# Feed-forward tails of a macaron encoder step: the third token tile's first step before the second tile's steps

## The chip, the cores and the metric

The kernel runs on one core of a Trainium2 chip. The metric is device time in microseconds, the median of several executions. The profiled execution is one of its own; its span runs from the first to the last instruction that the profile shows.

## The reference

The reference is one inference step of a two-layer trunk over 384 tokens (256 of a prompt, 128 of eight running streams), with a width of 1024, in float32. Each layer is a feed-forward block, a token mixer and a second feed-forward block, each between two norms:

```python
def swiglu_ffn(x, w_gate, w_up, w_down):
    return (jax.nn.silu(x @ w_gate) * (x @ w_up)) @ w_down

h = swiglu_ffn(rms_norm(x, norm_pre[i, 0]), ffn_w_gate[i, 0], ffn_w_up[i, 0], ffn_w_down[i, 0])
x = x + 0.5 * rms_norm(h, norm_post[i, 0])
```

The mixer of layer 0 is gated linear attention (GLA), that of layer 1 a spatial gating unit (SGU). So there are six blocks in a row: ffn, GLA, ffn, ffn, SGU, ffn. The hidden width of the feed-forward is 4096. Between two blocks, y of the old block must be normed and added to x, and the new x normed again, before the new block can multiply it.

## The kernel before

**Tiles.** The 384 tokens are three tiles of 128 (t = 0, 1, 2). A weight arrives in chunks of 128 x 2048 numbers (1 MB) in one of two raw buffers. ACT rounds it to its high part (`round_chunk`, L505, tile whi) and DVE subtracts to get the low part (`split_chunk`, L828, tile wlo); whi and wlo have four slots (NSLOT). Each product is made of three, high by high, high by low and low by high, so every step counts three matmuls of 128 x 128 by 128 x 512 for each piece of 128 rows and 512 columns.

**The order on an engine is written out by hand.** Each engine runs its own list of instructions in order and waits on semaphores. A chunk's slot is free when the step named for it in `freed` (L345) is done; `round_chunk(n)` waits for that.

**The tail of a block** (`tail`, L1478) multiplies the last chunks of the down projection: three in a feed-forward block, four in GLA, three in the SGU (TAIL_OF, L51). A step (t, c) multiplies tile t by chunk c: two k pieces by two halves of the output by three products, 12 matmuls (`down_step`, L1461). Before the tail the sums of all tiles are built chunk by chunk; in the tail they are finished tile by tile, so that tile 0's y is complete while tiles 1 and 2 are still multiplied. In a feed-forward tail the order is (0,0), (0,1), (0,2), (1,0), (1,1), (1,2), (2,0), (2,1), (2,2). In GLA's tail (2,0) stands ahead of (1,0) already. The last step of a tile counts up y_mm; the last step that reads chunk 0 or chunk 1 counts up tail_mm, which frees that chunk's slot.

**The boundary.** ACT (`boundary`, L570), DVE (L928) and POOL (L1263) norm the tiles while TensorE finishes the tail. For one tile: ACT squares y (L518), DVE multiplies it by the gain (L842) and sums the mean (L840), POOL takes the power (L1261), DVE makes new x (L854), ACT squares it (L530), DVE means (L847), POOL takes the power, DVE norms into z (L870). TensorE transposes z into banks 6 and 7 (`turn_x`, L1378, matmuls at L1390), ACT rounds the transposed x (`hi_x`, L550) and DVE takes the low part (`lo_x`, L891). The same engines round and split the next block's chunks in between. ACT's list, with n0 for the next block's first chunk, is

```python
round_chunk(n0); square_y(b, 0); square_x(b, 0); square_y(b, 1)
hi_x(b, 0); round_chunk(n0 + 1); square_x(b, 1); round_chunk(n0 + 2)
square_y(b, 2); hi_x(b, 1); round_chunk(n0 + 3); square_x(b, 2)
```

and DVE's has `lo_x(b, 0)`, `split_chunk(n0 + 1)`, `mean_of_x(b, 1)`, `norm_x(b, 1)`, `scale_y(b, 2)`, `lo_x(b, 1)`, `new_x(b, 2)`, `split_chunk(n0 + 2)` in this order (`new_x(b, 1)` stands right ahead of them).

**The head** of the next block (`head`, L1438) multiplies the normed x by its first four chunks, in groups of 24 matmuls (`rows_group`, L1393) in the order HEAD_ORDER (L281). `turn_x(b, 1)` stands in the middle of its first group, after 12 matmuls, and `turn_x(b, 2)` 6 matmuls into its third. `turn_x(b, 0)` stands in the tail ahead (L1495). SP's load of chunk n waits for the split of chunk n - 2 (`load`, L351).

Of the kernel before, what the change touches and what calls it, by code (L numbers as in the profile page):

```python
# [16 lines left out]
NSLOT = 4  # L17
# [5 lines left out]
def build_trunk(nc, a, outs, plan):  # L23
# [55 lines left out]
    with ExitStack() as ctx:  # L79
# [228 lines left out]
        def split_done(n):  # L308
            return w_lo, n - 1
# [1063 lines left out]
        def _(pe):  # L1373
# [4 lines left out]
            def turn_x(b, t):  # L1378
                for h in range(2):
                    if (b, t, h) == (0, 0, 1):  # L1380
                        pe.wait_ge(z_first, 1)
                    else:
                        pe.wait_ge(xn_done, 6 * b + 2 * t + h + 1)
                    if b == 0 and t > 0:
                        pe.wait_ge((cols_low, cols_high)[h], 4 * t)
                    elif t > 0:
                        pe.wait_ge(x_lo, x_at(b, t - 1, h))
                    for k in range(4):
                        at = h * BANK + k * P
                        mm = pe.transpose(banks[6 + h][:, k * P:(k + 1) * P], z[:, t % 2, at:at + P], ident)  # L1390
                    mm.then_inc(xt_mm, 1)
# [69 lines left out]
            def down_step(n, k2, t, hi, lo, start, stop):  # L1461
                done = []
                for h in range(2):
                    w_hi_part, w_lo_part = w_part(n, k2, half(h), D)
                    out = banks[2 * t + h][:, :]
                    pe.matmul(out, hi[:, tokens(t)], w_hi_part, start=start, stop=False)  # L1466
                    pe.matmul(out, hi[:, tokens(t)], w_lo_part, start=False, stop=False)  # L1467
                    done.append(pe.matmul(out, lo[:, tokens(t)], w_hi_part, start=False, stop=stop))  # L1468
                return done
# [8 lines left out]
            def tail(b, tiles, first, before=lambda t, c: None):  # L1478
                count = TAIL_OF[plan[b][0]]
                n = chunk0[b + 1] - count  # L1480
                early = [(2, 0)] if count == NSLOT else []
                order = [(0, c) for c in range(count)] + early + [(1, c) for c in range(count)]
                order += [(2, c) for c in range(len(early), count)]
                for t, c in order:
                    before(t, c)
                    pe.wait_ge(*split_done(n + c))
                    for k2 in range(2):
                        final = c == count - 1 and k2 == 1
                        done = down_step(n + c, k2, t, *tiles[2 * c + k2], first and c == k2 == 0, final)
                        if final:  # L1490
                            for mm in done:
                                mm.then_inc(y_mm, 1)
                        elif k2 == 1 and (t, c) == max(order, key=lambda s: (s[1] == c, order.index(s))):
                            done[-1].then_inc(tail_mm, 1)
                        if (t, c, k2) == (NT - 1, len(early), len(early)) and b + 1 < LAST:  # L1495
                            turn_x(b + 1, 0)
# [6 lines left out]
            for b, (kind, layer, which) in enumerate(plan):  # L1503
                n0, f = chunk0[b], ffn_no[b]
                head(b)
                if kind == "ffn":
                    def h_tiles(i):
                        return [(hhi[:, (2 * i + k2) % 8, :], hlo[:, (2 * i + k2) % 8, :]) for k2 in range(2)]

                    for c in range(1, FC):  # L1510
                        for t in range(NT):
                            if t < 2 and c > 1:
                                pe.wait_ge(rows_prod, ALL * f + NT * (c - 1) + t + 2)
                            if t == 2:
                                pe.wait_ge(rows_silu, ALL * f + NT * c + 1)
                            rows_group(b, n0 + gate_chunk(c), t, banks[6 + t % 2][:, :], fresh=False).then_inc(g_mm, 1)
                        for t in range(NT):
                            if t < 2:
                                pe.wait_ge(rows_silu, ALL * f + NT * c + t + 2)
                            else:  # L1520
                                pe.wait_ge(rows_prod, ALL * f + NT * c + 1)
                            rows_group(b, n0 + gate_chunk(c) + 2, t, banks[7 - t % 2][:, :], fresh=False).then_inc(u_mm, 1)
                        pe.wait_ge(h_lo, ALL * f + NT * c)
                        for i in (2 * c - 2, 2 * c - 1):
                            if i < FB - 3:
                                down(n0 + down_chunk(i), h_tiles(i), i == 0)

                    def before_ffn(t, c):
                        if c == 1:
                            pe.wait_ge(h_lo, ALL * f + NT * (FC - 1) + t + 1)  # L1530

                    tail(b, h_tiles(FB - 3) + h_tiles(FB - 2) + h_tiles(FB - 1), False, before_ffn)
                if kind == "gla":
# [139 lines left out]
                    def before_gla(t, c):  # L1673
# [4 lines left out]
                        if (t, c) == (1, 0):  # L1678
                            pe.wait_ge(dec_done, dec_batch * HEADS)

                    tail(b, [(ohi[:, i, :], olo[:, i, :]) for i in range(HEADS * VT)], True, before_gla)
                if kind == "sgu":
                    for blk in range(2, VB):
# [44 lines left out]
                    def before_sgu(t, c):  # L1728
                        if t == 0:
                            pe.wait_ge(u_lo, min(2 * (UB - 2 + c), 2 * UB - 1))  # L1730
                            if c == 2:
                                pe.wait_ge(u_lo_last, 1)

                    tail(b, u_tiles(UB - 3) + u_tiles(UB - 2) + u_tiles(UB - 1), False, before_sgu)


# [48 lines left out]
```

## Time and profile before

| what | us |
|---|---|
| median of 3 runs | 2086.33 (2086.09 to 2086.54) |
| the profiled execution | 2086.31 |
| its span | 2084.2 |
| TensorE busy, products | 2074.9 |
| TensorE busy, weight loads | 1738.4 |
| DVE busy | 965.1 |
| ACT busy | 711.9 |
| POOL busy | 156.6 |

PE is TensorE's products, PEld its weight loads, which run beside the products. Shares of busy time are averages over the span. A busy PE is not proof of a PE without pauses, since its ends are modelled: pauses are read from the list of waits and from the starts in the timeline. Times in the timeline are from the span's start.

### The profile page before, as it was taken

How to read it: one execution, taken by the hardware profiler on the slowest of the kernel's cores; microseconds unless marked ns; L12 is line 12 of the kernel's file. 1: busy time of each engine (PE TensorE's matmuls, PEld its weight loads, DVE VectorE, ACT ScalarE, POOL GpSimd, SP SyncE). 2: the span in 40 equal slices, each digit the busy share in tenths (PEclk: the TensorE clock that was granted, in tenths of full speed). 3: DMA queues.
4: the chain of work that ended last, by engine and by line, in shares of the span. 5: the costliest groups of instructions: out<-in, count | busy, mean ns of one | idle time of the engine just before them, and what ended most of it. 6: DMA issues, size and time to landing. Idle time of an engine off the chain costs nothing.

```text
span 2084.2 us, 23626 instructions
## 1 busy us (share of the span) xinstructions
PE 2074.9 (100%) x9688; PEld 1738.4 (83%) x9688; DVE 965.1 (46%) x984; ACT 711.9 (34%) x790; POOL 156.6 (8%) x159
## 2 busy tenths in 40 slices
PE   9999999999999999999999999999999999999998
PEld 7888888898788888888888888888999888888887
DVE  6433344636654444436443343465644464433334
ACT  5322322454333322224322233343333343322232
POOL 0000000002200000000000000010544400000000
PEclk9999999999999999999999999999999999999999
DMA  6554444464445444435444444444434335444442
GB/s 206 170 174 136 136 138 156 125 196 147 146 123 191 136 145 151 155 121 162 140 161 140 142 159 153 157 144 153 164 119 134 136 105 168 148 150 161 137 136 86
DMA packets 188608, 307.90 MB, mean 148 GB/s; under 512 B 16419, under 2 KB 88355, under 8 KB 188374
## 3 DMA queue, kind: packets, MB, share of 16 engines
q1 hardware_dynamic: 181926, 291.68, 42.6%
q0 software_dynamic: 4016, 13.67, 2.1%
q8 instruction: 77, 1.26, 0.2%
q10 hardware_dynamic: 2560, 1.05, 0.2%
q14 instruction: 29, 0.24, 0.0%
HBM read 273.31 MB, written 7.86 MB: 135 GB/s over the span
## 4 chain that ended last, share of the span: by engine, by line
PE 98%; DMA 1%; issue 1%; POOL 0%; DVE 0%; ACT 0%; DVEq 0%; POOLq 0%; ACTq 0%
PE bank L1407 19%; PE bank L1406 19%; PE bank L1405 19%; PE bank L1466 10%; PE bank L1467 10%; PE bank L1468 10%; PE bank L1456 2%; PE bank L1458 2%; PE bank L1457 2%; PE bank L1704 1%; PE bank L1390 1%; DMA gla_state_sample<-s_sb 1%; PE bank L1417 0%; PE bank L1555 0%; PE bank L1556 0%
## 5 line engine op out<-in xcount | busy, mean ns | idle before, releaser
L828 DVE TENSOR_TENSOR wlo_sb<-raw_sb,whi_sb 128x2048 fp32r<-128x2048 f32 x243 | 550.6, 2276 | 530.4 <-ACT whi_sb L505 530.3
L1405 PE MATMUL bank<-whi_sb,xhi_sb 128*128 128x512 f32 x1704 | 663.8, 390 | 0.0
L1407 PE MATMUL bank<-whi_sb,xlo_sb 128*128 128x512 f32 x1704 | 663.0, 389 | 0.0
L1406 PE MATMUL bank<-wlo_sb,xhi_sb 128*128 128x512 f32 x1704 | 662.9, 389 | 0.0
L505 ACT ACTIVATE whi_sb<-raw_sb 128x2048 fp32r<-128x2048 f32 x243 | 456.7, 1905 | 542.2 <-PE bank L1407 355.4
L1407 PEld LDWEIGHTS bank<-whi_sb,xlo_sb 128*128 128x128 f32 x1704 | 319.9, 188 | 66.3
L1406 PEld LDWEIGHTS bank<-wlo_sb,xhi_sb 128*128 128x128 f32 x1704 | 319.9, 188 | 66.0
L1405 PEld LDWEIGHTS bank<-whi_sb,xhi_sb 128*128 128x128 f32 x1704 | 319.9, 188 | 66.0
L1466 PE MATMUL bank<-whi_sb,hhi_sb 128*128 128x512 f32 x768 | 299.0, 389 | 0.0
L1468 PE MATMUL bank<-whi_sb,hlo_sb 128*128 128x512 f32 x768 | 298.8, 389 | 0.0
L1467 PE MATMUL bank<-wlo_sb,hhi_sb 128*128 128x512 f32 x768 | 298.8, 389 | 0.0
L1468 PEld LDWEIGHTS bank<-whi_sb,hlo_sb 128*128 128x128 f32 x768 | 144.2, 188 | 29.9
L1466 PEld LDWEIGHTS bank<-whi_sb,hhi_sb 128*128 128x128 f32 x768 | 144.2, 188 | 29.8
L1467 PEld LDWEIGHTS bank<-wlo_sb,hhi_sb 128*128 128x128 f32 x768 | 144.2, 188 | 29.8
L1019 DVE TENSOR_TENSOR hlo_sb<-moved_sb,hhi_sb 128x512 fp32r<-128x512 f32 x96 | 60.9, 686 | 224.8 <-ACT hhi_sb L648 224.8
L904 DVE TENSOR_TENSOR rows_g_sb<-bank,rows_g_sb 128x512 f32<-128x512 f32 x96 | 66.3, 691 | 196.7 <-PE bank L1407 196.7
L637 ACT ACTIVATE rows_g_sb<-bank 128x512 f32<-128x512 f32 x84 | 50.0, 595 | 263.9 <-PE bank L1407 263.5
L648 ACT ACTIVATE hhi_sb<-moved_sb 128x512 fp32r<-128x512 f32 x96 | 54.0, 623 | 238.5 <-DMA moved_sb<-turned_sb 238.3
L1261 POOL TENSOR_TENSOR rstd_y_sb<-mean_y_sb,minus_half_sb 128x1 f32<-128x1 f32 x18 | 9.9, 548 | 1538.4 <-DVE mean_y_sb L840 1538.4
L1456 PE MATMUL bank<-xhi_sb,whi_sb 128*128 128x384 f32 x256 | 86.1, 336 | 0.0
L1458 PE MATMUL bank<-xhi_sb,wlo_sb 128*128 128x384 f32 x256 | 85.7, 335 | 0.0
L1457 PE MATMUL bank<-xlo_sb,whi_sb 128*128 128x384 f32 x256 | 85.6, 334 | 0.0
(167 smaller groups left out, 1423.6 us busy)
## 6 DMA issues: line engine op xcount, KB each, us to landing
raw_sb<-ffn_w_up SPq DMA_DIRECT2D x64, 1024.0 KB, 5.6
raw_sb<-ffn_w_down SPq DMA_DIRECT2D x64, 1024.0 KB, 4.9
raw_sb<-ffn_w_gate SPq DMA_DIRECT2D x62, 1024.0 KB, 5.3
raw_sb<-sgu_w_in SPq DMA_DIRECT2D x24, 1024.0 KB, 5.0
moved_sb<-turned_sb SPq DMA_DIRECT2D x448, 48.0 KB, 2.0
raw_sb<-sgu_w_out SPq DMA_DIRECT2D x12, 1024.0 KB, 4.9
raw_sb<-gla_w_in SPq DMA_DIRECT2D x11, 1024.0 KB, 5.2
raw_sb<-gla_w_out SPq DMA_DIRECT2D x4, 1024.0 KB, 5.6
```

The costliest lines, as they stand in the source:

```text
L505: act.activation(whi[:, n % NSLOT, filled(n)], raw[:, n % NRAW, filled(n)], ACT.Copy).then_inc(w_hi, 1)
L828: dve.tensor_tensor(wlo[:, n % NSLOT, filled(n)], raw[:, n % NRAW, filled(n)], whi[:, n % NSLOT, filled(n)].bitcast(F32), ALU.subtract).th ...
L904: dve.tensor_tensor(rows_g[:, t, :], bank[:, :], rows_g[:, t, :], ALU.mult).then_inc(rows_prod, 1)
L1405: pe.matmul(out, xhi[:, k, tokens(t)], w_hi_part, start=k == 0, stop=False)
L1406: pe.matmul(out, xhi[:, k, tokens(t)], w_lo_part, start=False, stop=False)
L1407: mm = pe.matmul(out, xlo[:, k, tokens(t)], w_hi_part, start=False, stop=k == DK - 1)
L1456: pe.matmul(out, w_hi_part, xhi[:, k, :], start=k == 0, stop=False)
L1457: pe.matmul(out, w_hi_part, xlo[:, k, :], start=False, stop=False)
L1458: mm = pe.matmul(out, w_lo_part, xhi[:, k, :], start=False, stop=k == DK - 1)
L1466: pe.matmul(out, hi[:, tokens(t)], w_hi_part, start=start, stop=False)
L1467: pe.matmul(out, hi[:, tokens(t)], w_lo_part, start=False, stop=False)
L1468: done.append(pe.matmul(out, lo[:, tokens(t)], w_hi_part, start=False, stop=stop))
```

## The change

In the tails of the feed-forward blocks too, step (2,0) is issued ahead of (1,0). The SGU's tail stays as it is, and so does GLA's.

```diff
             def tail(b, tiles, first, before=lambda t, c: None):
                 count = TAIL_OF[plan[b][0]]
                 n = chunk0[b + 1] - count
-                early = [(2, 0)] if count == NSLOT else []
+                early = [(2, 0)] if plan[b][0] != "sgu" else []
                 order = [(0, c) for c in range(count)] + early + [(1, c) for c in range(count)]
                 order += [(2, c) for c in range(len(early), count)]
```

The new order of a feed-forward tail is (0,0), (0,1), (0,2), (2,0), (1,0), (1,1), (1,2), (2,1), (2,2). Two other things are worked out from `early` and `order` in the same function, in lines that the diff doesn't touch. The last step that reads chunk 0 is now (1,0), so tail_mm counts up there. And `turn_x(b + 1, 0)`, whose place is given by `(t, c, k2) == (NT - 1, len(early), len(early))`, moves from the middle of step (2,0) to the end of step (2,1).

## Rows read from the trace of the kernel before

**Rows 1.** The page: busy time, chain that ended last, DMA issues
```profile
PE 2074.9 (100%) x9688; PEld 1738.4 (83%) x9688; DVE 965.1 (46%) x984; ACT 711.9 (34%) x790; POOL 156.6 (8%) x159
...
PE 98%; DMA 1%; issue 1%; POOL 0%; DVE 0%; ACT 0%; DVEq 0%; POOLq 0%; ACTq 0%
...
raw_sb<-ffn_w_up SPq DMA_DIRECT2D x64, 1024.0 KB, 5.6
```

**Rows 2.** TensorE's waits, all: line, waited for, us in total, times, longest
```profile
PE bank L1500 <- DVE whi_sb L1004: 2.0, 1, 2.0
PE bank L1626 <- POOL q_pair_sb L1305: 0.5, 2, 0.3
PE bank L1390 <- DVE z_sb L961: 0.4, 1, 0.4
```

**Rows 3.** Timeline of PE, boundary of blocks 2 and 3: start, us, what, count
```profile
962.83 1.04 PE L1390 MATMUL bank<-consts_sb,z_sb 128*128 128x128 f32 x8
...
970.52 0.39 PE L1405 MATMUL bank<-whi_sb,xhi_sb 128*128 128x512 f32 x1
...
973.25 1.03 PE L1390 MATMUL bank<-consts_sb,z_sb 128*128 128x128 f32 x8
974.04 0.48 PE L1405 MATMUL bank<-whi_sb,xhi_sb 128*128 128x512 f32 x1
```

**Rows 4.** Busy by stretch (tail of block 2, GLA): engines, PEclk, DMA share, GB/s
```profile
945.16:970.52 25.36, 25.36 (x117) 21.09 (x116) 16.83 (x22) 14.84 (x25) 2.16 (x4) 1.00 0.39 126
440.00:560.00 120.00, 119.46 (x823) 103.76 (x822) 69.34 (x108) 56.17 (x95) 23.64 (x26) 1.00 0.49 163
```

**Rows 5.** Timeline of ACT at the same boundary
```profile
956.23 0.64 ACT L530 ACTIVATE z_sb<-x_sb 128x512 f32<-128x512 f32 x1 [1.93 <-DVE x_sb L854]
...
963.47 1.09 ACT L550 ACTIVATE xhi_sb<-bank 128x512 fp32r<-128x512 f32 x2 [1.01 <-PE bank L1390]
965.34 1.92 ACT L505 ACTIVATE whi_sb<-raw_sb 128x2048 fp32r<-128x2048 f32 x1 [0.79 <-PE bank L1468]
...
973.89 1.09 ACT L550 ACTIVATE xhi_sb<-bank 128x512 fp32r<-128x512 f32 x2 [2.25 <-PE bank L1390]
974.86 1.92 ACT L505 ACTIVATE whi_sb<-raw_sb 128x2048 fp32r<-128x2048 f32 x1
```

**Rows 6.** Timeline of DVE at the same boundary
```profile
955.44 1.41 DVE L854 SCALAR_TENSOR_TENSOR x_sb<-z_sb,rstd_y_sb,x_sb 128x512 f32<-128x512 f32 x2
...
958.57 1.41 DVE L870 SCALAR_TENSOR_TENSOR z_sb<-x_sb,rstd_x_sb,g_pre_sb 128x512 f32<-128x512 f32 x2 [0.71 <-POOL rstd_x_sb L1261]
...
963.35 1.42 DVE L854 SCALAR_TENSOR_TENSOR x_sb<-z_sb,rstd_y_sb,x_sb 128x512 f32<-128x512 f32 x2
...
967.29 2.29 DVE L828 TENSOR_TENSOR wlo_sb<-raw_sb,whi_sb 128x2048 fp32r<-128x2048 f32 x1 [1.32 <-ACT whi_sb L505]
...
970.37 1.41 DVE L870 SCALAR_TENSOR_TENSOR z_sb<-x_sb,rstd_x_sb,g_pre_sb 128x512 f32<-128x512 f32 x2 [0.66 <-POOL rstd_x_sb L1261]
```

**Rows 7.** Timeline of PE near the start of the kernel
```profile
1.99 5.06 PE L1500 MATMUL bank<-whi_sb 128*128 128x512 f32 x11 [1.99 <-DVE whi_sb L1004]
...
20.39 1.09 PE L1390 MATMUL bank<-consts_sb,z_sb 128*128 128x128 f32 x8
21.24 0.48 PE L1430 MATMUL bank<-whi_sb,xhi_sb 128*128 128x512 f32 x1
```

**Rows 8.** Timeline at the boundary behind GLA, PE and DVE
```profile
569.80 1.04 PE L1390 MATMUL bank<-consts_sb,z_sb 128*128 128x128 f32 x8
...
576.43 1.41 DVE L870 SCALAR_TENSOR_TENSOR z_sb<-x_sb,rstd_x_sb,g_pre_sb 128x512 f32<-128x512 f32 x2 [0.66 <-POOL rstd_x_sb L1261]
...
578.87 1.04 PE L1390 MATMUL bank<-consts_sb,z_sb 128*128 128x128 f32 x8
```

**Rows 9.** Timeline of PE, boundary of blocks 0 and 1
```profile
397.20 1.03 PE L1390 MATMUL bank<-consts_sb,z_sb 128*128 128x128 f32 x8
```

**Rows 10.** Timeline of ACT in the last block's tail
```profile
2069.19 0.60 ACT L518 ACTIVATE junk_sb<-bank 128x512 f32<-128x512 f32 x1 [6.69 <-PE bank L1468]
```

## The prediction, with its working

> **What bounds the kernel now.** Read the page's busy shares and the chain first: TensorE is busy for 2074.9 of 2084.2 us, and 98% of the chain that ended last is TensorE [rows 1]. So a microsecond is gained only where TensorE pauses, and lost wherever it is made to pause. The list of TensorE's waits comes next, since busy time of pipelined products can hide a pause: three entries of 2.9 us together, at the start and in the GLA stage, none of them in a feed-forward tail [rows 2]. The starts in the timeline agree: around a boundary of two feed-forward blocks a product starts every 0.227 us (12 from 970.52 to 973.25) and all that stands between products there is the eight transposes of the normalised x, 0.79 us to the next product and a further 0.09 us behind it (962.83 to 970.52 is 7.69, which is 30 products or 6.81, and 0.88) [rows 3]. The granted clock is 1.00 in the tail (the full level, 2.4 GHz) [rows 4]. The tails therefore have nothing to give back. The question is only whether the new order makes TensorE wait.
>
> **What moves.** A step of a tail is 12 products, 2.73 us. A feed-forward tail has nine: tile 0's three, tile 1's, tile 2's. With the change tile 2's first step is fourth. Work and operands are the same. No DMA is issued by the step, so no load moves with it. Four things move in the four feed-forward tails.
>
> 1. Tile 2's first step, earlier by 8.2 us. It needs chunk 0, which tile 0's first step has used, and halves of h from the group before. No wait.
>
> 2. Tile 1's steps, later by 2.73 us. Its y is then complete two steps ahead of the tail's end, not three. New x of tile 1 was under way on DVE at 963.35 for 1.42 us [rows 6]; that becomes 966.08, done at 967.5. The next thing on DVE, the low part of tile 0's x, can't begin before ACT has rounded its first half, at some 968.1 by the chain below. So this costs nothing; without those 0.6 us of cover each 0.1 us would add as much to the pause below. Tile 1's wait for the last h gets 2.73 us more room, which is worth nothing, as no wait stands there [rows 2].
>
> 3. The release of chunk 0's slot of whi/wlo, earlier by 5.4 us (behind tile 1's first step, not tile 2's). Its user is the rounding of the next block's second chunk on ACT. Before, this waited 0.79 us for that release [rows 5]. But in ACT's order it stands behind the rounding of tile 0's transposed x, which waits for the transposes. So what counts is the fourth.
>
> 4. The transposes of the next block's tile 0 (turn_x). The condition at L1495 is (t, c, k2) == (NT-1, len(early), len(early)). With len(early) = 0 it fires in the middle of step (2,0), 2.5 steps ahead of the end; with len(early) = 1 it fires at the end of step (2,1), one step ahead. The head's start stays at 970.52, so the transposes go from 962.83 to 970.52 - 2.73 - 0.88 = 966.91, 4.08 us later. (By the same sum the old place is 962.82, as the row has it [rows 3].) The transposes of tile 1 stay due at 973.25, twelve products into the head.
>
> **The chain between the two.** From the first transposes to the second there is one chain over ACT, DVE and POOL: round tile 0's x, round chunk 2, split it on DVE, mean of tile 1's x (its instruction stands behind that split), power on POOL, norm. The lags from start to start:
> - transposes to rounding x 0.64 (962.83, 963.47); rounding x to rounding the chunk 0.97, from tile 1's place, where the chunk has nothing else to wait for (973.89, 974.86); rounding to split 1.95 (965.34, 967.29); split to norm, with the mean and POOL's power in it, 3.08 (967.29, 970.37) [rows 3, 5, 6]. Sum 6.64.
> - So the norm starts at 966.91 + 6.64 = 973.55. Before it was at 970.37, ready over a microsecond ahead of its use.
> - The norm is two halves in 1.41, the second starting about 0.66 behind the first. A first half of this length frees its reader 0.79 behind its own start (955.44 to 956.23) [rows 5, 6]. So TensorE has the first half at 974.34, 1.09 late, and the second at about 973.55 + 1.46 = 975.01.
> - Four transposes follow the second half. Where TensorE took eight of them from rest, the next product started 0.85 behind the first (20.39, 21.24) [rows 7]; four make 0.43, and I take 0.44. The product that starts at 974.04 now would start at 975.45: 1.41 us late.
>
> The sum of the lags is not mine alone: the GLA tail already has the early step. There the transposes start at 569.80 and the norm of tile 1 at 576.43, 6.63 us [rows 8]. That tail has four chunks, so its second transposes are due at 578.87, 9.07 us behind the first, and nothing waits. In a feed-forward tail with three chunks the distance is 6.34, and the chain doesn't fit.
>
> **How often.** The last block has no next block. The three boundaries behind the feed-forward blocks 0, 2 and 3 pay, alike in their distances: from transposes to transposes it is 10.42 us at the middle one [rows 3], and the first one has the same picture from 397.20 on [rows 9]. 3 x 1.41 = 4.2; with a few hundredths for each restart I take 1.43 each, 4.3 us. In the last block tile 1's squares go from 2069.19 [rows 10] to 2071.92, and tile 2's stay where they are, three steps behind 2069.19, at 2077.4; squares, mean, power and new x of tile 1 take under 4 us. Nothing.
>
> **What is late next.** Behind the pause the products run on, and whatever follows tile 1 is shifted. The load of the fourth chunk waits for the split of the second, which ends at 972.8 and not 969.6 (967.29 and 2.29) [rows 6]. With the page's 5.6 us to landing [rows 1] it is there at 978.4. Rounding it (1.92), from the squares to the norm (2.34, as tile 0 had from 956.23 to 958.57) [rows 5, 6] and 1.46 to the norm's second half make 984.1. Its transposes are due 42 products behind 975.45, at 985.1. That fits by 1.0 us. The same walk in the SGU's head, with two bias sums and two Gelus ahead of tile 2's rounding, leaves some 0.6 us by the same durations. So no second wait, but the cover is thin: it is gone if a load takes 1.0 us longer than the median.
>
> **Rivals.**
> - A second wait at some or all of the three boundaries, by a late fourth chunk. 0.5 to 1 us each: 2091.5 to 2093.5. Chance 0.12.
> - The clock falls with the pause. The first eleven products of the kernel, from rest, take 5.06 us, 0.46 each against 0.227 [rows 7]. If each pause cost such a stretch, 11 x 0.23 = 2.6 us each come on top: 2098.4. Against it: the pauses of 0.3 us in the GLA stage [rows 2, 4] leave the granted clock at 1.00 over that stage. None of the rows shows a pause of 1.1 us. Chance 0.03.
> - Part is given back (the end on the other side of the line: not slower). TensorE waits 0.5 us in the GLA stage for POOL's q_pair [rows 2]. If POOL is paced there by its state loads and not by TensorE, the time lost at the first boundary is absorbed there, up to 0.5 us: 2090.1, within 0.2%. It decides from any absorption over 0.1 us. Against it: q_pair hangs on q, which comes from TensorE's own products. Chance 0.08.
> - The change doesn't cost what it says: some chain piece is shorter when its engine is idle, and the pauses come to 0.3 to 1.1 us each: 2087.3 to 2089.6, no difference. Against it: GLA's 6.63. Chance 0.10. A gain would need a pause in a tail that the trace doesn't have: 0.02.
>
> [...]
>
> **How the numbers follow.** The profiled execution took 2086.31 us, 2.1 over its span of 2084.2, and the median of the runs is 2086.33. The forecast (chance 0.65) is 2086.3 + 4.3 = 2090.6, with 1.2 to 1.6 a pause 2089.9 to 2091.1. 0.2%, about what a measurement here can tell from no change, is 4.17 us or 2090.5: the forecast lies on that line, a hair above. I split it 0.38 above, 0.27 below. Slower 0.38 + 0.12 + 0.03, and 0.02 of rounding: 0.55. Same 0.27 + 0.08 + 0.10 less the rounding: 0.43. Faster 0.02. The range leaves out the clock, half of the second waits and the lower half of the cheap pauses: 2089.0 to 2092.6.
>
> **What would show it.** Right: TensorE waits for z_sb of DVE L870 at three places of about 1.1 us before the transposes' first half and 0.25 before the second; the transposes of tile 0 start 6.3 us ahead of where tile 1's are due; the pitch behind stays 0.227; GLA's boundary is unchanged. Wrong: no wait on L870, or waits on xlo_sb or wlo_sb behind it, a pitch of 0.43 behind a pause, or a difference of span that isn't three times one pause.

## The result and the profile after

| | before | after |
|---|---|---|
| median | 2086.26 us (18 runs) | 2090.26 us (18 runs, 2089.84 to 2090.82) |
| ratio | | 1.0019, 95% interval 1.0013 to 1.0026 |
| the profiled execution | 2086.31 | 2090.78 |
| its span | 2084.2 | 2088.6 |

The change costs 4.0 us, 0.19%. In the profiled execution, whose span is 4.4 us longer, 4.2 of them are three pauses of TensorE. Its list of waits has one entry that [rows 2] lacks. The columns are us in total, times, longest.

```profile
PE bank L1390 <- DVE z_sb L870: 2.9, 3, 1.0
PE bank L1500 <- DVE whi_sb L1004: 2.0, 1, 2.0
PE bank L1626 <- POOL q_pair_sb L1305: 0.6, 2, 0.3
PE bank L1390 <- DVE z_sb L961: 0.3, 1, 0.3
```

L1390 are the transposes, L870 is the norm that makes z. The page's busy times hardly show it: TensorE has 2076.5 us now against 2074.9 in [rows 1], so it even looks busier, and its share goes only from 100% to 99%. The chain shows it: TensorE's share has gone from 98% to 96%, and DVE and POOL are on it with 1% each.

```profile
PE 2076.5 (99%) x9688; PEld 1737.7 (83%) x9688; DVE 965.6 (46%) x984; ACT 712.6 (34%) x790; POOL 156.7 (8%) x159
...
PE 96%; DMA 1%; issue 1%; DVE 1%; POOL 1%; ACT 0%; SPq 0%; DVEq 0%; POOLq 0%; ACTq 0%
```

The boundary of blocks 2 and 3, PE (start, us, what, idle before and what ended it), against [rows 3]:

```profile
968.55 1.04 PE L1390 MATMUL bank<-consts_sb,z_sb 128*128 128x128 f32 x8
...
974.65 0.39 PE L1407 MATMUL bank<-whi_sb,xlo_sb 128*128 128x512 f32 x1
976.00 1.32 PE L1390 MATMUL bank<-consts_sb,z_sb 128*128 128x128 f32 x8 [0.95 <-DVE z_sb L870]
977.07 0.47 PE L1405 MATMUL bank<-whi_sb,xhi_sb 128*128 128x512 f32 x1
```

ACT and DVE there, against [rows 5, 6]:

```profile
969.19 1.09 ACT L550 ACTIVATE xhi_sb<-bank 128x512 fp32r<-128x512 f32 x2 [2.37 <-PE bank L1390]
970.16 1.92 ACT L505 ACTIVATE whi_sb<-raw_sb 128x2048 fp32r<-128x2048 f32 x1
```

```profile
967.72 1.41 DVE L854 SCALAR_TENSOR_TENSOR x_sb<-z_sb,rstd_y_sb,x_sb 128x512 f32<-128x512 f32 x2
969.82 1.29 DVE L891 TENSOR_TENSOR xlo_sb<-bank,xhi_sb 128x512 fp32r<-128x512 f32 x2 [0.68 <-ACT xhi_sb L550]
972.11 2.29 DVE L828 TENSOR_TENSOR wlo_sb<-raw_sb,whi_sb 128x2048 fp32r<-128x2048 f32 x1 [1.00 <-ACT whi_sb L505]
974.32 0.21 DVE L847 TENSOR_SCALAR mean_x_sb<-ss_x_sb 128x1 f32<-128x1 f32 x1
975.19 1.42 DVE L870 SCALAR_TENSOR_TENSOR z_sb<-x_sb,rstd_x_sb,g_pre_sb 128x512 f32<-128x512 f32 x2 [0.66 <-POOL rstd_x_sb L1261]
```

How to read it. Between the two sets of transposes a product would have to start 0.23 us behind 974.65, the transposes start 1.35 behind it: a gap of 1.12. The second set then takes 1.07 us to the next product and not 0.79, because its second half waits for the second half of z: 0.28 more. Together 1.40. The other two boundaries have the same: gaps of 1.11 to 1.12, and 1.07 us for the set. Up the chain, the norm starts 6.64 us behind the first transposes (968.55 to 975.19). Its four lags are those of the prediction's sum, each one: 0.64 (968.55, 969.19), 0.97 (970.16), 1.95 (972.11) and 3.08 (975.19). The idle of 1.00 us ahead of the split says who holds up DVE: ACT's rounding of the chunk, which follows the rounding of tile 0's x without a gap.

Three pauses are 4.2 us of the 4.4 by which the spans differ. The other 0.2 was lost before 21 us: the third set of transposes of the kernel's start is at 20.59 and not 20.39 [rows 7], long before any tail. In the ten profiles of the experiments that set starts between 20.19 and 20.70, so it is the start that varies. The GLA stage varies too: from tile 2's transposes behind block 0 to tile 1's behind GLA it takes 160.84 us before (418.03 to 578.87) and 160.85 in the changed kernel, but between 160.36 and 160.85 in nine of the ten profiles below. It goes with the wait for q_pair, which is not in the list at 160.36 and 0.6 us at 160.85. So a few tenths between two single executions say nothing of the tails.

### The profile page after: what moved, and what is told of

The parts are those of the page before. It is cut to its first block, busy times and chain, and to the rows that moved or that the text cites. A ratio compares the mean times of both kernels' runs of the same rounds, so it can differ in the third digit from the quotient of the medians.

```text
span 2088.6 us, 23626 instructions
## 1 busy us (share of the span) xinstructions
PE 2076.5 (99%) x9688; PEld 1737.7 (83%) x9688; DVE 965.6 (46%) x984; ACT 712.6 (34%) x790; POOL 156.7 (8%) x159
## 4 chain that ended last, share of the span: by engine, by line
PE 96%; DMA 1%; issue 1%; DVE 1%; POOL 1%; ACT 0%; SPq 0%; DVEq 0%; POOLq 0%; ACTq 0%
PE bank L1407 18%; PE bank L1406 18%; PE bank L1405 18%; PE bank L1466 10%; PE bank L1468 10%; PE bank L1467 10%; PE bank L1456 2%; PE bank L1457 2%; PE bank L1458 2%; PE bank L1704 1%; PE bank L1390 1%; DMA gla_state_sample<-s_sb 1%; DMA x_sb<-x_prompt 0%; PE bank L1555 0%; PE bank L1556 0%
## 5 line engine op out<-in xcount | busy, mean ns | idle before, releaser
L1405 PE MATMUL bank<-whi_sb,xhi_sb 128*128 128x512 f32 x1704 | 663.8, 390 | 0.0
L1405 PEld LDWEIGHTS bank<-whi_sb,xhi_sb 128*128 128x128 f32 x1704 | 319.9, 188 | 66.0
L1468 PE MATMUL bank<-whi_sb,hlo_sb 128*128 128x512 f32 x768 | 298.8, 389 | 0.0
L1468 PEld LDWEIGHTS bank<-whi_sb,hlo_sb 128*128 128x128 f32 x768 | 144.1, 188 | 29.8
```

The source lines that it names most:

```text
L1405: pe.matmul(out, xhi[:, k, tokens(t)], w_hi_part, start=k == 0, stop=False)
```

## The experiments

Times are medians, each beside the kernel before on the same chip (2086.0 to 2086.5). They ask in turn which of the moved things costs, why it costs, and how the cost grows. A triple such as (1, 2, 0) names the place of the transposes: behind half 0 of step (1,2).

**Which part: the order of the steps or the place of the transposes.** The new order, transposes at their old time:

```diff
-                        if (t, c, k2) == (NT - 1, len(early), len(early)) and b + 1 < LAST:
+                        turn_at = (1, 2, 0) if plan[b][0] == "ffn" else (NT - 1, len(early), len(early))
+                        if (t, c, k2) == turn_at and b + 1 < LAST:
```

> The new order of steps, with the transposes of the next block's tile 0 back at their old time: in the middle of the seventh step, which is (1,2) in the new order. Theory (the place of the transposes is the whole cost): no pause ahead of tile 1's transposes, 2086.3, the same as the kernel before. The norm of tile 1 is ready by 973.2 in the old frame, just in time, since ACT takes tile 1's squares first. Rival (the order of the steps costs something itself, by tile 1's y coming a step later): pauses stay, 1 us and more each, 2089 to 2090.

Measured: 2087.53 us against 2086.20, 1.3 more. The same edit, with (2, 1, 1) and in the old order of steps:

> The old order of steps in every tail, and only the transposes of tile 0 moved to the end of step (2,1), one step ahead of the end. Theory: the same three pauses of 1.40 us as in the changed kernel, 2090.3 to 2090.5. Rival (the order): no pause, 2086.3.

Measured: 2090.25 against 2086.20, and in the list of waits the entry of the changed kernel:

```profile
PE bank L1390 <- DVE z_sb L870: 2.9, 3, 1.0
```

So the transposes alone give the whole cost, and moving the steps isn't needed for it. But the first of the two missed: neither 0 nor a full pause, but 1.3. The trace has it at the same place, in small: in the middle boundary the transposes start 0.35 us behind the product before them and the next product 1.07 behind them, 0.12 and 0.28; the other two have 0.15 and 0.11, and the same 0.28. Its DVE rows show another chain than the changed kernel's:

```profile
965.73 0.69 DVE L842 TENSOR_TENSOR z_sb<-bank,g_post_sb 128x512 f32<-128x512 f32 x1 [5.12 <-ACT junk_sb L518]
...
967.37 1.42 DVE L854 SCALAR_TENSOR_TENSOR x_sb<-z_sb,rstd_y_sb,x_sb 128x512 f32<-128x512 f32 x2
968.70 1.28 DVE L891 TENSOR_TENSOR xlo_sb<-bank,xhi_sb 128x512 fp32r<-128x512 f32 x2
969.90 2.28 DVE L828 TENSOR_TENSOR wlo_sb<-raw_sb,whi_sb 128x2048 fp32r<-128x2048 f32 x1
972.10 0.21 DVE L847 TENSOR_SCALAR mean_x_sb<-ss_x_sb 128x1 f32<-128x1 f32 x1
972.96 1.42 DVE L870 SCALAR_TENSOR_TENSOR z_sb<-x_sb,rstd_x_sb,g_pre_sb 128x512 f32<-128x512 f32 x2 [0.66 <-POOL rstd_x_sb L1261]
```

Here DVE runs without a gap from tile 1's y to its norm, but for 0.66 us in which POOL takes the power. The chain doesn't start at the transposes but at tile 1's last products, and my expectation had put these 0.88 us too early: with the transposes in the middle of step (1,2), their 0.88 us lie ahead of tile 1's last six products. A further run puts the transposes right behind these, with (1, 2, 1):

> The new order with the transposes of the next block's tile 0 right behind tile 1's last product, at the end of step (1,2), 6 products later than in the run of the order alone. Theory (the 0.43 us pauses of that run come from the transposes themselves, 0.88 us that lay ahead of tile 1's last products and delayed its y by as much): tile 1's squares start 0.88 us sooner, its norm is ready in time, no pause, 2086.2. Rival (the order costs 0.43 a boundary wherever the transposes are): 2087.5.

Measured: 2086.26 against 2086.01, ratio 1.0001 (0.9992 to 1.001). Its profile has no wait at a boundary. Tile 1's norm (DVE) starts 1.59 us ahead of its transposes (PE), and these are at their time:

```profile
971.65 1.41 DVE L870 SCALAR_TENSOR_TENSOR z_sb<-x_sb,rstd_x_sb,g_pre_sb 128x512 f32<-128x512 f32 x2 [0.66 <-POOL rstd_x_sb L1261]
...
973.24 1.03 PE L1390 MATMUL bank<-consts_sb,z_sb 128*128 128x128 f32 x8
```

So the new order costs nothing by itself; what it takes is room, down to where the transposes' own 0.88 us count.

**The last block,** which has no transposes behind it, alone in the new order:

```diff
-                early = [(2, 0)] if plan[b][0] != "sgu" else []
+                early = [(2, 0)] if plan[b][0] == "gla" or b + 1 == LAST else []
```

> The new order in the last block's tail alone, the other feed-forward tails as before. Theory: the last block has no transposes behind it and tile 1's norm hides under tile 2's steps, 0, 2086.3. Rival (tile 1's later y delays the squares, the stores or the end): 0.3 to 2.7 us, 2086.6 to 2089.

Measured: 2086.29 against 2086.47, ratio 1.0000 (0.9991 to 1.0009). In the changed kernel's own trace tile 1's and tile 2's squares there are 5.44 us apart and not 8.16 (2069.19 in [rows 10] and 2077.35), with four idle microseconds still between them (start, us, ACT):

```profile
2076.37 0.60 ACT L518 ACTIVATE junk_sb<-bank 128x512 f32<-128x512 f32 x1 [9.41 <-PE bank L1468]
...
2081.81 0.60 ACT L518 ACTIVATE junk_sb<-bank 128x512 f32<-128x512 f32 x1 [3.97 <-PE bank L1468]
```

**Why the chain is too long: the chunk in it.** ACT rounds the second chunk ahead of tile 1's squares and DVE splits it ahead of tile 1's y, behind feed-forward blocks:

```diff
+                    after_ffn = plan[b - 1][0] == "ffn"
+                    if after_ffn:
+                        round_chunk(n0 + 1)
                     square_y(b, 1)
                     hi_x(b, 0)
-                    round_chunk(n0 + 1)
+                    if not after_ffn:
+                        round_chunk(n0 + 1)
...
                     norm_x(b, 0)
+                    after_ffn = plan[b - 1][0] == "ffn"
+                    if after_ffn:
+                        split_chunk(n0 + 1)
                     scale_y(b, 1)
                     new_x(b, 1)
                     lo_x(b, 0)
-                    split_chunk(n0 + 1)
+                    if not after_ffn:
+                        split_chunk(n0 + 1)
```

> The changed kernel with the next block's second chunk rounded ahead of tile 1's squares on ACT and split ahead of tile 1's y on DVE, behind feed-forward blocks. Its slot is free there only because of the new order. Theory (the chain between the two sets of transposes doesn't fit because the chunk's 1.8 and 2.2 us lie in it): the chain shrinks to some 4.7 us against a distance of 6.3, no pause, 2086.3. Rival (the distance is too short for tile 1's own chain, chunk or not): pauses of about 1 us stay, 2089 to 2090.

Measured: 2086.21 against 2086.20, ratio 1.0001 (0.9992 to 1.0009), with no wait at a boundary. ACT takes the chunk at 958.75, the moment tile 1's first step frees its slot, and the squares at 963.45 find it idle (lines behind the edit have higher numbers: TensorE's L1476 is L1468 of the other kernels, DVE's L874 is L870):

```profile
958.75 1.92 ACT L505 ACTIVATE whi_sb<-raw_sb 128x2048 fp32r<-128x2048 f32 x1 [1.04 <-PE bank L1476]
...
963.45 0.60 ACT L518 ACTIVATE junk_sb<-bank 128x512 f32<-128x512 f32 x1 [2.78 <-PE bank L1476]
```

```profile
970.50 1.41 DVE L874 SCALAR_TENSOR_TENSOR z_sb<-x_sb,rstd_x_sb,g_pre_sb 128x512 f32<-128x512 f32 x2 [0.66 <-POOL rstd_x_sb L1269]
```

The transposes are as late as in the changed kernel, at 966.65, and the norm starts 3.85 us behind them, at 970.50, not 6.64 (forecast: some 4.7). So tile 1's own chain fits the distance, and what doesn't fit is the chunk that lies in it. The earlier release of the slot, worth nothing in the changed kernel, is what makes this order possible: in the old order the slot came free for ACT at 965.34 [rows 5], behind tile 1's squares (before, ACT):

```profile
960.99 0.60 ACT L518 ACTIVATE junk_sb<-bank 128x512 f32<-128x512 f32 x1 [3.38 <-PE bank L1468]
```

The same from the other side: the split moved behind tile 1's norm on DVE.

```diff
                     lo_x(b, 0)
-                    split_chunk(n0 + 1)
+                    if plan[b - 1][0] != "ffn":
+                        split_chunk(n0 + 1)
                     mean_of_x(b, 1)
                     norm_x(b, 1)
+                    if plan[b - 1][0] == "ffn":
+                        split_chunk(n0 + 1)
```

> The changed kernel with the split of the second chunk behind tile 1's mean and norm on DVE, behind feed-forward blocks. The norm comes 0.9 us earlier. Theory (what TensorE waits for is whatever is last on DVE): the pause ahead of the transposes falls to about 0.5 us, and a wait for the low part of the chunk takes its place, 1.8 us: 2.3 together, 2093.3; with the fourth chunk's load late behind it (it waits for this split) a second wait at tile 2's transposes and the fourth chunk's split of about 1.2 more each, 2096.8. Rival (the norm alone counts): 0.5 each, 2087.8.

Measured: 2097.00 against 2086.47, ratio 1.0052 (1.004 to 1.0065). The wait has changed its place and grown. The middle boundary, PE (L1393 and L1408 here are L1390 and L1405 of the other kernels):

```profile
976.21 1.32 PE L1393 MATMUL bank<-consts_sb,z_sb 128*128 128x128 f32 x8
979.07 0.50 PE L1408 MATMUL bank<-whi_sb,xhi_sb 128*128 128x512 f32 x1 [1.54 <-DVE wlo_sb L828]
```

The second waits are there too. At the third boundary the transposes of tile 2 wait twice for z and the fourth chunk's low part follows late (PE's weight loads):

```profile
1387.26 0.42 PEld L1393 LDWEIGHTS bank<-consts_sb,z_sb 128*128 128x128 f32 x4 [0.57 <-DVE z_sb L870]
1387.92 0.42 PEld L1393 LDWEIGHTS bank<-consts_sb,z_sb 128*128 128x128 f32 x4 [0.24 <-DVE z_sb L870]
1390.12 0.19 PEld L1408 LDWEIGHTS bank<-whi_sb,xhi_sb 128*128 128x128 f32 x1 [0.59 <-DVE wlo_sb L828]
```

At the middle boundary the transposes of tile 2 start 14.14 us behind tile 1's, and before it was 10.42. Of these 3.72 us, 2.07 are waits up to 979.07. The other 1.65 come with a lower clock: granted 0.56 from 979.1 to 983.0, and 1.00 behind the same waits at the other two boundaries.

The median, 2097.0, meets the forecast of 2096.8, but not by the forecast's parts. In the profiled execution each boundary loses 2.2 us up to the product behind tile 1's transposes, as forecast (2.3). The second waits were to be 1.2 at each boundary and are 0.8, none and 1.2; the clock's 1.65 at the middle one, which was not in the forecast, makes up for it. That the sums agree is in part luck. How waits and clock share the sum in the other executions the profile can't say.

**How the cost grows with the distance.** The changed kernel, only the place of the transposes moved: with (2, 1, 0) half a step (1.36 us) earlier.

> The changed kernel with the transposes half a step (6 products, 1.36 us) earlier, in the middle of step (2,1). Theory (the pause is chain less distance): 1.40 less 1.36, so 0 to 0.05 us each, 2086.3 to 2086.5. Rival (a wait on a slot or a load sets the pause, not the distance): the pauses stay as they are, 2090.3.

Measured: 2086.17 against 2086.20. Three products later (0.68 us), which is three products into step (2,2):

> The changed kernel with the transposes 3 products (0.68 us) later, behind the first half of step (2,2). Theory: pauses of 1.40 and 0.68, so 2.08 each, 6.2 in all, 2092.4 to 2092.5 if the clock holds. Behind the pauses of 2.45 and 0.3 us it fell at two of three boundaries for 1.6 us more each; if it falls here at n of three, 2092.5 and 1.6 n, so up to 2097.3. The granted clock behind each pause tells which. My forecast: it falls at one of them in the profile, since a wait of 1.5 us behind one of 0.5 was enough at one boundary of the run with the norm ahead of the split.

Measured: 2092.27 against 2086.01 (2092.21 to 2094.18). The pauses are 1.79 ahead of the first half and 0.28 to 0.29 ahead of the second at all three boundaries, 2.08 together, and the clock did not fall at any of them in the profile: my forecast of one fall missed. Half a step later, with (2, 2, 0):

> The changed kernel with the transposes half a step (1.36 us) later, in the middle of step (2,2). Theory: 1.40 and 1.36, so 2.76 us each, 8.3 in all, 2094.5; the pitch behind the pause stays 0.227. Rival (the clock falls behind a pause of over 2 us): a pitch of 0.43 to 0.46 behind it, 2 us and more on top of each, 2100.

Measured: 2097.77 against 2086.47, 11.3 more where the pauses alone give 8.3. Here the theory's pauses are there, and at two boundaries the rival's fall of the clock on top of them. The stretches up to the pause's end and behind it, for the first and the second boundary, and the one behind it for the third (stretch, length, busy and count of PE, PEld, DVE, ACT, POOL, granted clock, DMA share, GB/s):

```profile
405.00:409.90 4.90, 2.63 (x12) 1.83 (x10) 3.23 (x5) 4.81 (x9) 0.55 (x1) 1.00 0.10 9
410.90:414.60 3.70, 3.70 (x13) 2.98 (x11) 3.70 (x8) 2.21 (x3) 0.55 (x1) 0.54 0.54 209
414.60:420.00 5.40, 5.40 (x26) 4.46 (x25) 4.74 (x5) 2.33 (x6) 0.55 (x1) 1.00 0.39 103
975.00:979.90 4.90, 2.61 (x13) 1.82 (x11) 3.23 (x5) 4.81 (x9) 0.54 (x1) 1.00 0.12 17
980.90:984.50 3.60, 3.60 (x12) 2.82 (x11) 3.60 (x8) 1.97 (x3) 0.54 (x1) 0.53 0.52 201
...
1379.70:1383.40 3.70, 3.70 (x19) 3.09 (x18) 3.70 (x8) 2.04 (x3) 0.54 (x1) 1.00 0.52 197
```

Behind the first two pauses the granted clock is 0.54 and 0.53, near the lower of its two levels (1.2 GHz), and 12 and 13 matmuls run in a stretch where the third boundary, at 1.00, has 19. All three pauses are alike: 2.45 and 0.28. From start to start a product takes 0.43 us and not 0.227, 0.20 more, for eight products. With the fall the boundary loses 4.35 us, without it 2.74.

Last, the transposes behind the tail's end, with (2, 2, 1):

> The changed kernel with the transposes behind the tail's last step, right ahead of the head. Theory: the head's first product waits 1.1 us for the low part of tile 0's x, and the transposes of tile 1 wait 2.7 and 0.3 more, 4.14 in all at each of three boundaries, 12.4, 2098.7; the pitch stays 0.227. Rival (the clock falls behind pauses of this size): 2.6 us and more on top of each, over 2106.

Measured: 2100.63 against 2086.47 (2099.34 to 2103.57), 14.2 more. Its waits:

```profile
PE bank L1390 <- DVE z_sb L870: 7.0, 3, 2.3
PE bank L1405 <- DVE xlo_sb L891: 3.2, 3, 1.1
```

These are the two waits that were forecast. By the starts, the first product comes 1.32 us late, tile 1's transposes 2.50 and what follows them 0.28 more (forecast 1.1, 2.7 and 0.3). At the second boundary the two sets of transposes start 7.44 us apart (974.77, 982.21), 3.84 more than the transposes and the head's twelve products take, and 0.28 follow in the second set: 4.12 against 4.14. The granted clock behind the pause of 2.50 is 0.50 at the first and the third boundary (412.8 to 415.0, 1382.1 to 1384.4) and 1.00 at the second. Here the fall catches the last transposes and five or six products: from tile 1's transposes to tile 2's it is 12.12 and 12.23 us at these two boundaries against 10.71 at the second, so 1.4 and 1.5 us for a fall. That makes 12.4 and 2.9, or 15.3; the profiled execution took 15.0 more than the median before. The five executions lie between 12.9 and 17.1 more, and only that one has a trace. Both forecasts missed: the theory had no fall of the clock in it, and the rival's price for one, 2.6 us and more at each of three boundaries, was too high.

All places in one table: how many steps the transposes stand ahead of the head, and the cost in us:

| place | steps ahead of the head | forecast without the clock | measured |
|---|---|---|---|
| middle of (2,1) | 1.5 | 0 | 0.0 |
| end of (2,1), the change | 1 | 4.3 | 4.0 |
| (2,2), 3 products in | 0.75 | 6.2 | 6.3 |
| middle of (2,2) | 0.5 | 8.3 | 11.3 |
| behind (2,2) | 0 | 12.4 | 14.2 |

## Why the prediction was right, point by point

- *TensorE is the bound and the tails have nothing to give back.* Right. Four kernels that differ from the one before in the tail's order or in the place of the transposes, but have no pause at a boundary, took its time within 0.25 us: the transposes half a step earlier or behind tile 1's last product, the chunk in the gap, the last block alone. None is faster beyond the noise.
- *The cost is the transposes', which follow `len(early)` without being in the diff.* Right, shown by the old order with only them moved, 2090.25 against 2090.26.
- *The chain of 6.64 us against a distance of 6.34.* Right to the hundredth: 968.55 to 975.19. With the 1.64 us by which this head starts later (972.16, not 970.52), the sum had put the norm at 975.19, the transposes at 975.98 (measured 976.00) and the next product at 977.09 (measured 977.07). All four lags agree, so no two errors cancel. Each lag had been taken from a place where the same two instructions stood back to back (for the chunk's rounding behind tile 1's x, 0.97, and not from tile 0's place, where it is 1.87), and the GLA tail had the whole chain already.
- *1.43 a pause, 4.3 in all.* A little high. The pause is 1.39 to 1.40, so the restart costs nothing beyond what the four transposes' rows held; the few hundredths that I added had no row behind them. Three of 1.39 are 4.2. The medians say 4.0, and 4.05 for the run of the transposes alone. These 0.15 to 0.2 us are of the size of what the kernel's start and the GLA stage do from run to run, but a median should even that out, and where they go is not shown.
- *On which side of 0.2%.* The forecast lay on that line and I gave the upper side a little more. It came out on the lower one, 0.19%. Three pauses of 1.40 alone would lie on the line too (4.2 against 4.17); it is the unexplained 0.2 us between them and the medians that put it below. On which side it fell says nothing about the mechanism.
- *The release of chunk 0's slot, earlier by 5.4 us.* It is 6.3: the old release had the transposes' 0.88 us ahead of it as well. The sum left them out, and so did the expectation of the run of the order alone, where it mattered. Here it didn't, as the prediction says, since ACT takes the chunk behind tile 0's x.
- *Tile 1's later y costs nothing, with 0.6 us of cover.* Right here: new x ends at 969.1 and DVE waits 0.68 us for ACT behind it. The run of the order alone showed the cover gone, by 0.88 us that I had not put into its expectation.
- *No second wait, by 1.0 us.* Right, with more room: the fourth chunk's load, issued at 974.43, let ACT start at 979.61, 5.2 us later, and the norm of tile 2 was ready 1.6 ahead of its transposes. That the cover is thin was right too: with the second chunk's split at 976.73 instead of 972.11, the second waits came.
- *The clock holds.* Right for this size of pause, at all three boundaries of the changed kernel (granted 1.00 behind each). It does not hold in the kernel with pauses of 2.45 us. My price for a fall, 2.6 us each from the eleven first products, was too high: it is 1.6 behind a pause of 2.45. Nor were those products a measure of it: the trace gives them a granted clock of 1.00 (1.9 to 7.0 us), so what made them slow is not shown.
- *Part given back in the GLA stage.* Not in the profiled execution: the wait for q_pair is 0.6 and not 0.5, and the stage takes 160.85 us against 160.84. For the medians it stays open, since the stage is up to 0.48 us shorter in other profiles (160.36 with the transposes half a step earlier, which has no wait for q_pair).
- *Some chain piece is shorter, pauses of 0.3 to 1.1.* No: they are 1.39 to 1.40.

The Trainium skill's "TensorE: Matmul & The Clock Gate", section "HAM oscillation", tells of a kernel that falls to half rate behind each of its waits for data, which it gives as some 3 to 5 us long. No run here has a TensorE pause of that length, so its account is not tested by these traces. What they add is below it: pauses of 2.45 us did it at two places of one execution and not at the third, and the single pauses of 1.40 and 2.08 us at none of the profiled ones.

## What to carry to other kernels

A step that is moved moves everything whose place is worked out from the same list: look for each use of the list, not at the diff alone. Where one engine is the bound, time the chain that leaves it and comes back to it, lag by lag, and compare it with the distance in its own instructions; what doesn't fit is the cost, and taking a piece out of the chain (here a chunk's rounding and split) is worth as much as moving its start. Half a step of room, 1.36 us, decided between nothing and 1.4 us at each boundary.

## What the runs showed of the hardware

The granted clock fell to about half behind pauses of 2.45 us at two of three boundaries of one execution, for eight products, 1.6 us each. With the transposes behind the tail's end it fell behind pauses of 2.50 at two of three, for 1.4 and 1.5 us. It stayed at 1.00 behind 1.40 at all three boundaries, and behind 2.08 at all three of the profiled execution; one of that kernel's other runs was 1.9 us above their median, which would fit one fall but has no trace. In the run with the norm ahead of the split it fell once in three, 1.65 us, behind two pauses close together: by the starts 0.4 and 1.8 us, with eight transposes in between. So the same pause can cost the clock at one boundary and not at the next, and why is not shown. A sum of pauses can be short of the cost, and the clock's part can't be read from the waits: it is in the granted clock and in the starts of the products behind.
